# Down projections of two chunks as block products, and norm statistics from split sums of squares, in a two-layer encoder

## The chip, the cores and the metric

The program runs on one core of a Trainium2 chip. The metric is the device time of one execution in microseconds (us). Engines are named as in the profile: PE (TensorE matmuls), PEld (its weight loads), DVE (VectorE), ACT (ScalarE), POOL (GpSimd) and SP (SyncE, which issues the loads of weights). PE ran at its upper level of 2.4 GHz through the whole profiled execution (mean granted clock 0.998).

## What is computed

Two layers over two batches of 256 tokens with shared weights, so every product has 512 token columns. Cut to what matters:

```
h = x + 0.5 * swiglu(rmsnorm(x), ffn1_wg, ffn1_wu, ffn1_wd)
u = rmsnorm(h); p = u @ w_in
h = h + concat(retention(p), diff_attention(p)) @ w_out
h = h + 0.5 * swiglu(rmsnorm(h), ffn2_wg, ffn2_wu, ffn2_wd)
x = rmsnorm(h)

swiglu(x, wg, wu, wd) = (silu(x @ wg) * (x @ wu)) @ wd
```

The model width is 1024 (8 tiles of 128), the inner width of a feed-forward block 2816 (22 tiles), and the combined projection w_in has 28 tiles. All of it is float32.

## The kernel before

**Three matmuls for one product.** Each float32 operand is split into a rounded part and a remainder, both in the format that PE takes at full rate, and a product is the sum hi*hi + hi*lo + lo*hi. Helper `three` issues the three matmuls (lines 693 to 695). For weights, ACT makes the rounded part (a copy into `w_hi`) and POOL the remainder (`raw - w_hi`, into `w_lo`).

**A feed-forward block (FFN).** There are four: two in each layer. Its 22 inner tiles come in chunks of 8, 8 and 6 (`CHUNKS`). The first two tiles are plain products ("classic", 512 columns at a time) and run while the operand mixtures of the others are made. The remaining 20 are "fast": gate and up projection of one tile together form a 2x2 block product (two halves of the width by two batches), which a Strassen-Winograd scheme does in seven products p1 to p7 instead of eight. A fast tile is 7 x 4 x 3 = 84 matmuls of 256 columns. PE takes them in the order p1, p6, p2, p5, p7, p4, p3.

**What a fast tile asks of the other engines.** The weights of a tile land as two 512 KB blocks (gate and up). POOL then does, for tile i+1 or i+2: the remainder of the gate (`lo_gate`, 1024 elements per partition, line 596), two differences of blocks (`differences`, 512 each, lines 606 and 608; the second ends with the signal `t13_done`), the remainder of the differences (`lo_differences`, 1024, line 615) and of the block b22 (`lo_b22`, 512, line 623). Between `differences` and `lo_differences` of a tile stands ACT: on `t13_done` it copies one difference to PSUM (`copy_t1`, line 1135) and then rounds both (`hi_differences`, line 1117), and only then can POOL go on. From the copy DVE makes the sum t2 (`sum_t2`, line 1602), ACT rounds it, DVE takes its remainder (`lo_t`, line 1613), and PE can start p6 of that tile. POOL's order in the loop over tiles is

```
lo_differences(l, f, c, i + 1)
lo_b22(l, f, c, i + 1)
lo_gate(l, f, c, i + 2)
differences(l, f, c, i + 2)
```

DVE also puts the seven products together (lines 1620 to 1650), scales by the norm factor, multiplies gate and up (1656 to 1665), and takes the remainder of the result (`lo_gated`, 1594); ACT does SiLU (1158) and the rounding (1162).

**Down projections.** After each chunk come eight plain products of 512 columns (`down_part`), one for each tile of the width, accumulated over the tiles of the chunk; DVE adds half of each to `h` (`add_output`, line 1548). In this stage POOL has only the remainders of the down weights to do (line 587) and then opens the next chunk: `lo_gate`, `differences` and so on for its first two tiles stand behind the down weights in POOL's order.

**Norms and the attention part.** A norm factor comes from a sum of squares over partitions: DVE adds the squares of the 8 tiles into `acc`, PE multiplies them with a matrix of ones in float32 (`statistic`, line 806, and lines 1070 and 1072 at a layer's end), and ACT makes the factor by a logarithm and an exponential (lines 1188 and 1191). The attention part runs in steps of one projection each (`STEPS`, 5.4 us of PE). In each, DVE takes the projection over from PSUM (`take_over`, line 1957), and PE may start projection t (from 5 on) only when t-1 take-overs are done (`proj_free`). The first four projections are the retention gates `rg`, on which ACT runs SiLU. The decay tables and the attention's scalar functions (`layer_functions`, four parts, small DVE operations on 8 columns and some on 384 columns) are computed during the down projections of the second chunk of a layer's first FFN, on DVE between its additions to `h`.

**Layer end.** At the end of the first layer the final norm's factor is made before the next layer's opening, and `scale_h` (line 1552, one operation on 512 columns for each tile of `h`) runs between the additions of the next layer's first down projections.

Every engine runs its instructions in the written order and waits on semaphores.

Of the kernel before, what the change touches and what calls it, by code (L numbers as in the profile page):

```python
# [35 lines left out]
P = 128  # L36
# [40 lines left out]
def tiles_in(c):  # L77
    return range(CLASSIC if c == 0 else 0, CHUNKS[c])


def place(c, i):
    return i - tiles_in(c)[0]


def fast_index(f, c, i):
    return f * FAST + sum(len(tiles_in(b)) for b in range(c)) + place(c, i)


def down_unit(f, c, k):
    return E_FFN[f] + E_DOWN + KD * c + k  # L90


RAW_AT, TILES_OF = {}, []
for _f in range(2):
    for _e in range(2 * CLASSIC):
        RAW_AT["e", E_FFN[_f] + _e] = _e % 2
    TILES_OF += [UT] * (2 * CLASSIC)
    for _c in range(len(CHUNKS)):
        for _i in tiles_in(_c):
            for _w in range(2):  # L100
                RAW_AT["t", fast_index(_f, _c, _i), _w] = 2 * (1 - place(_c, _i) % 2) + _w
        for _k in range(KD):
            RAW_AT["e", down_unit(_f, _c, _k)] = 2 * (1 - _k // 2 % 2) + _k % 2
        TILES_OF += [CHUNKS[_c]] * KD
# [79 lines left out]
FUNCTIONS_AFTER = (0, 1, 2, 4)  # L184
BIAS_STEPS = [(0, 0), (0, KD - 1), (1, KD - 1)]


def build(nc, x, w_gu, w_dn, w_p, w_o, par, lam_vec, table, one_hot, cossin, rel, ident_in, centre_in, y):
    with ExitStack() as ctx:
# [21 lines left out]
        decay = sb("decay", [P, HEADS, WIN])  # L211
# [21 lines left out]
        with ExitStack() as ffn_only:  # L233
            def sb_ffn(name, shape, dt=F32):
# [10 lines left out]
            u43 = sb_ffn("u43", [P, 2, SEQ])  # L245


        s1 = sb("s1", [P, 2, T])
# [12 lines left out]
                s4[:, :, :].rearrange("p a (j k) -> p a j k", j=QT)]  # L261
        NEG_LAM, Q_GAIN, SUB_GAIN = (lam[:, i:i + 1] for i in (2, 3, 4))
# [6 lines left out]
        one_hot_rows = decay[0:32, :, :].rearrange("p a b -> p (a b)")[:, 0:LINE]  # L269
        table_rows = decay[0:32, 2, 0:HEADS]  # L270
# [7 lines left out]
        down = [banks[2], banks[3]]  # L278
        prod = {1: banks[0][:, 0:SEQ], 2: banks[1][:, 0:SEQ], 6: banks[1][:, SEQ:T], 5: banks[4][:, 0:SEQ],
# [6 lines left out]
        next_sq = [banks[4], banks[5]]  # L286
        first_sq = [banks[4], banks[5], banks[7], banks[3]]
# [32 lines left out]
        par_in = signal("par_in", 16 * 5)  # L320
# [52 lines left out]
        out_done = signal("out_done", KD * (2 * len(CHUNKS) + 1))  # L373
# [114 lines left out]
        def _(sp):  # L488
# [17 lines left out]

            def opening():
# [9 lines left out]
            def load_ffn(l, f):  # L517
# [46 lines left out]
        def _(pool):  # L564
# [61 lines left out]
            def chunk_opening(l, f, c):  # L626
# [3 lines left out]
                if c == 0:  # L630
                    lo_gate(l, f, c, i + 1)
# [1432 lines left out]
```

## Time and profile before

| what | value |
|---|---|
| three runs, median (lowest to highest) | 1898.19 us (1897.99 to 1898.59) |
| the profiled execution's own time | 1898.53 us |
| its span (first to last instruction) | 1896.7 us |
| PE busy | 1879.3 us, 99% |
| PEld busy | 1673.4 us, 88% |
| POOL busy | 1206.0 us, 64% |
| DVE busy | 1143.2 us, 60% |
| ACT busy | 910.6 us, 48% |
| chain that ended last: PE / POOL / DVE / ACT | 88% / 6% / 2% / 2% |
| DMA | 186.46 MB, 98 GB/s over the span |

Busy time of PE counts the pipelined length of each matmul, so 99% says only that PE almost always had one in flight. What a stage costs PE is read from the distance between starts, which the view of windows gives as time over number of matmuls.

### The profile page before, as it was taken

To read this page: it belongs to the slowest core of one execution; us is meant where nothing else is said; L and a number is where in the kernel's file an instruction comes from. 1 tells how busy PE (TensorE), PEld (TensorE's weight loads), DVE (VectorE), ACT (ScalarE), POOL (GpSimd) and SP (SyncE) were. 2 spreads that over 40 slices of the span, in tenths; PEclk is the share of its full clock that TensorE was granted. 3 is DMA by queue.
4 is the path that set the end of the run, shared out by engine and by line. 5 is a ranking of instruction groups with operands and counts; after the bars stand their busy time and mean duration, and the time that the engine had idled before them with its cause. 6 is when DMAs were issued, how large, how long until landed. Compare 5 with 4: busy or idle time off the path is not lost.

```text
span 1896.7 us, 29712 instructions
## 1 busy us (share of the span) xinstructions
PE 1879.3 (99%) x11518; PEld 1673.4 (88%) x11518; DVE 1143.2 (60%) x1865; ACT 910.6 (48%) x1505; POOL 1206.0 (64%) x814
## 2 busy tenths in 40 slices
PE   9999999999999999999999999999999999999997
PEld 7989989878888989989889898998778889899896
DVE  7727657438756745727676476663587477366273
ACT  7525445456425534524565254445564365255252
POOL 6867767555435767857468576765554377678582
PEclk9999999999999999999999999999999999999999
DMA  4333323232223232332224223223222133324231
GB/s 157 137 99 125 134 84 112 78 100 67 67 67 111 90 112 90 106 97 105 83 101 157 73 106 112 89 90 111 78 67 78 46 111 112 111 90 134 67 110 69
DMA packets 54999, 186.46 MB, mean 98 GB/s; under 512 B 6440, under 2 KB 7976, under 8 KB 54860
## 3 DMA queue, kind: packets, MB, share of 16 engines
q1 hardware_dynamic: 53136, 181.61, 28.7%
q10 hardware_dynamic: 1724, 2.96, 0.5%
q8 instruction: 92, 1.51, 0.3%
q14 instruction: 47, 0.39, 0.1%
HBM read 182.44 MB, written 3.15 MB: 98 GB/s over the span
## 4 chain that ended last, share of the span: by engine, by line
PE 88%; POOL 6%; DVE 2%; ACT 2%; issue 1%; DMA 0%; SPq 0%; DVEq 0%; ACTq 0%; POOLq 0%
PE bank L693 17%; PE bank L695 17%; PE bank L694 17%; PE pair L693 9%; PE pair L695 9%; PE pair L694 9%; POOL w_lo L596 2%; PE pair L988 1%; POOL w_lo_x L615 1%; POOL w_lo L615 1%; PE pair L1012 1%; PE bank L973 1%; PE bank L1024 1%; PE bank L731 1%; PE bank L740 1%
## 5 line engine op out<-in xcount | busy, mean ns | idle before, releaser
L587 POOL TENSOR_TENSOR w_lo<-raw,w_hi 128x512 fp32r<-128x512 f32 (+1 forms) x240 | 314.8, 1336 | 382.5 <-ACT w_hi L1091 382.2
L693 PE MATMUL bank<-hg_hi,w_hi 128*128 128x256 f32 (+1 forms) x1396 | 447.1, 320 | 0.7 <-DVE bank L1581 0.7
L694 PE MATMUL bank<-hg_lo,w_hi 128*128 128x256 f32 (+1 forms) x1396 | 441.4, 316 | 0.0
L695 PE MATMUL bank<-hg_hi,w_lo 128*128 128x256 f32 (+1 forms) x1396 | 441.2, 316 | 0.0
L693 PEld LDWEIGHTS bank<-hg_hi,w_hi 128*128 128x128 f32 x1396 | 264.8, 190 | 22.1 <-issue 3.9
L694 PEld LDWEIGHTS bank<-hg_lo,w_hi 128*128 128x128 f32 x1396 | 265.0, 190 | 18.2 <-issue 1.2
L695 PEld LDWEIGHTS bank<-hg_hi,w_lo 128*128 128x128 f32 x1396 | 265.1, 190 | 17.6
L1091 ACT ACTIVATE w_hi<-raw 128x1024 fp32r<-128x1024 f32 (+1 forms) x120 | 124.2, 1035 | 262.2 <-PE bank L695 124.6
L1548 DVE SCALAR_TENSOR_TENSOR h<-pair,h 128x512 f32<-128x512 f32 x100 | 68.9, 690 | 258.6 <-PE pair L695 258.5
L693 PE MATMUL pair<-a_hi,w_hi 128*128 128x512 f32 x440 | 172.7, 393 | 1.9 <-issue 1.3
L695 PE MATMUL pair<-a_hi,w_lo 128*128 128x512 f32 x440 | 171.7, 390 | 0.0
L694 PE MATMUL pair<-a_lo,w_hi 128*128 128x512 f32 x440 | 171.3, 389 | 0.0
L615 POOL TENSOR_TENSOR w_lo_x<-raw,w_hi_x 128x1024 fp32r<-128x1024 f32 x40 | 96.4, 2411 | 88.1 <-ACT w_hi_x L1117 88.1
L693 PE MATMUL bank<-mix_hi,w_hi_x 128*128 128x256 f32 x480 | 135.9, 283 | 1.8 <-DVE u L1626 1.0
L615 POOL TENSOR_TENSOR w_lo<-raw_x,w_hi 128x1024 fp32r<-128x1024 f32 x40 | 96.5, 2411 | 63.0 <-ACT w_hi L1117 63.0
L693 PE MATMUL bank<-mix_hi,w_hi 128*128 128x256 f32 x480 | 135.3, 282 | 0.5 <-DVE w_lo L1613 0.4
L1158 ACT ACTIVATE bank<-bank 128x512 f32<-128x512 f32 x88 | 51.1, 581 | 175.8 <-DVE bank L1656 175.8
L695 PE MATMUL bank<-mix_hi,w_lo_x 128*128 128x256 f32 x480 | 135.3, 282 | 0.0
L694 PE MATMUL bank<-mix_lo,w_hi 128*128 128x256 f32 x480 | 135.1, 281 | 0.0
L694 PE MATMUL bank<-mix_lo,w_hi_x 128*128 128x256 f32 x480 | 134.9, 281 | 0.0
L695 PE MATMUL bank<-mix_hi,w_lo 128*128 128x256 f32 x480 | 134.5, 280 | 0.0
L596 POOL TENSOR_TENSOR w_lo<-raw_x,w_hi 128x1024 fp32r<-128x1024 f32 x40 | 96.3, 2408 | 17.8 <-ACT w_hi L1108 17.8
(292 smaller groups left out, 4904.0 us busy)
## 6 DMA issues: line engine op xcount, KB each, us to landing
raw<-in_w_gu SPq DMA_DIRECT2D x96, 512.0 KB, 3.7
raw_x<-in_w_gu SPq DMA_DIRECT2D x80, 512.0 KB, 4.1
raw<-in_w_p SPq DMA_DIRECT2D x56, 512.0 KB, 3.5
raw_x<-in_w_dn SPq DMA_DIRECT2D x32, 512.0 KB, 3.8
raw<-in_w_dn SPq DMA_DIRECT2D x32, 512.0 KB, 3.6
raw<-in_w_o SPq DMA_DIRECT2D x16, 512.0 KB, 3.4
raw_x<-in_w_dn SPq DMA_DIRECT2D x16, 384.0 KB, 3.4
raw<-in_w_dn SPq DMA_DIRECT2D x16, 384.0 KB, 3.5
```

The costliest lines, as they stand in the source:

```text
L587: ins = pool.tensor_tensor(columns(lo_[:, part, :]), source[:, part.start * P:part.stop * P], columns(hi[:, part, :]).bitcast(F32), ALU.su ...
L596: pool.tensor_tensor(columns(lo_), raw_tiles(RAW_AT["t", m, 0], UT), columns(hi).bitcast(F32), ALU.subtract).then_inc(g_lo, 1)
L615: pool.tensor_tensor(columns(lo_).rearrange("p (a b) -> p a b", a=2), both, columns(hi).rearrange("p (a b) -> p a b", a=2).bitcast(F32), A ...
L693: pe.matmul(out, hi[:, 0, :], m_hi, start=first, stop=False)
L694: pe.matmul(out, hi[:, 0, :], m_lo, start=False, stop=False)
L695: return pe.matmul(out, lo_[:, 0, :], m_hi, start=False, stop=last)
L731: pe.matmul(outs[s], w_hi[:, s, k, :], hg_hi[:, k, :], start=k == 0, stop=False)
L740: pe.matmul(outs[s], w_hi[:, s, k, :], hg_lo[:, k, :], start=False, stop=False)
L973: last = pe.matmul(o_diff[:, b * SEQ:(b + 1) * SEQ], v[:, b * QT + kt, hd_n, :], a_t[:, kt, :], start=kt == 0, stop=kt == QT - 1)
L1091: act.activation(columns(hi), raw_tiles(RAW_AT["e", e], TILES_OF[e]), ACT.Copy).then_inc(hi_done, 1)
L1158: act.activation(gated, gated, ACT.Silu).then_inc(silu_done, 1)
L1548: dve.scalar_tensor_tensor(out=h[:, k, :], in0=product, scalar=half, in1=h[:, k, :], op0=ALU.mult, op1=ALU.add).then_inc(h_ready, 1)
```

## The change

Chunks 0 and 1 of every FFN (`PAIRED = 2`) no longer end in plain down products. Two output tiles of such a chunk together form a 2x2 block product (even and odd tiles of the chunk by two batches), done with the same seven products p1 to p7 and by the same code as a fast tile. An FFN is now a list of 28 blocks (`BLOCKS`): 6 tiles, 4 output pairs, 8 tiles, 4 pairs, 6 tiles; then come the eight plain down products of the last chunk. The gated tiles of a paired chunk go into the mixtures that the block product needs (`s14_h`, `s14_l`, `s2_h`, `s2_l`, a new set of buffers); for these chunks the up half is not scaled by the norm factor, and the output pair is scaled instead (`pair_outputs`). The first pair of a chunk has its own order of products (`opening_pair`: p1, p7, then three quarters of p2, p5, p3, p6, then the last quarters, p4), because the chunk's last tiles come late.

The sums of squares are split too: ACT rounds the total (`norm_high`), DVE takes the remainder (`norm_low`), and PE multiplies both at full rate (`norm_matmuls`); the first norm of all and the last stay in float32. Their buffers are those of s2. At the first layer's end the statistic and its factor move into the next layer's opening. The decay table now shares its place with the FFN's buffers, so `layer_functions` moves into the attention part: part 0 ahead of the steps, parts 1 to 3 behind steps 0, 2 and 4 (`FUNCTIONS_AT`). `scale_h` moves into blocks 2 to 9 of the second layer's first FFN (`former_output`).

The diff, cut to its core:

```diff
+PAIRED = 2
+JS = UT // 2
+BLOCKS = []
+for _c in range(len(CHUNKS)):
+    BLOCKS += [("t", _c, _i) for _i in range(0 if _c else CLASSIC, CHUNKS[_c])]
+    if _c < PAIRED:
+        BLOCKS += [("d", _c, _q) for _q in range(KD // 2)]
+NB = len(BLOCKS)
...
-FUNCTIONS_AFTER = (0, 1, 2, 4)
+FUNCTIONS_AT = {0: 1, 2: 2, 4: 3}
...
+            s2_h = sb_ffn("s2_h", [P, JS, SEQ], F32R)
+            s2_l = sb_ffn("s2_l", [P, JS, SEQ], F32R)
+        decay = sb("decay", [P, HEADS, WIN])
...
+        norm_hi, norm_lo = (t[:, :, :].rearrange("p (a b) t -> p a (b t)", b=2) for t in (s2_h, s2_l))
...
@@ POOL @@
+            def lo_s2(l, f, c, j):
+                n = mixture_index(f, c, j)
+                pool.wait_ge(s2_hi, at(s2_hi, l, n + 1))
+                pool.tensor_tensor(s2_l[:, j, :], even[:, 0:SEQ], s2_h[:, j, :].bitcast(F32), ALU.subtract)\
+                    .then_inc(s2_lo, 1)
...
+                for b in range(NB):
+                    kind, c, i = BLOCKS[b - 1] if b else ("", 0, 0)
+                    if kind == "t" and c < PAIRED and i % 2:
+                        lo_s2(l, f, c, i // 2)
+                    if b + 1 < NB:
+                        lo_differences(l, f, b + 1)
+                        lo_b22(l, f, b + 1)
+                    if b == 0:
+                        lo_s2(l, f, 0, 0)
+                    if b + 2 < NB:
+                        lo_gate(l, f, b + 2)
+                        differences(l, f, b + 2)
+                    elif b + 2 == NB:
+                        lo(l, down_unit(f, 0))
+                for k in range(1, KD):
+                    lo(l, down_unit(f, k))
...
@@ PE @@
+            def norm_matmuls(l, n, buffer):
+                pe.wait_ge(norm_lo_done, at(norm_lo_done, l, n + 1))
+                pe.matmul(stat, ones_r[:, :], norm_hi[:, buffer, :], start=True, stop=False)
+                return pe.matmul(stat, ones_r[:, :], norm_lo[:, buffer, :], start=False, stop=True)
...
+                for b in range(NB):
+                    if first_pair(b):
+                        opening_pair(l, f, b)
+                        continue
+                    p1(l, f, b)
+                    p6(l, f, b)
...
@@ ACT @@
+                if kind == "t":
+                    silu(l, f, c, i)
+                copy_p1(l, f, b)
+                if not first_pair(b):
+                    hi_t4(l, f, b)
+                if paired and i % 2 == 0:
+                    copy_even(l, f, c, i)
+                if kind == "t":
+                    hi_gated(l, f, c, i)
+                if first_pair(b):
+                    hi_t4(l, f, b)
+                if paired and i % 2:
+                    hi_s14(l, f, c, i // 2)
+                    hi_s2(l, f, c, i // 2)
...
+                if b + 1 < NB:
+                    copy_t1(l, f, b + 1)
+                    hi_differences(l, f, b + 1)
+                    hi_t2(l, f, b + 1)
+                    hi_b22(l, f, b + 1)
+                    if b + 2 < NB:
+                        hi_gate(l, f, b + 2)
...
+                norm_high(l, 0)
                 factor(l, stat_index("mix"), rms[:, :], 1.0, rms_ready)
+                layer_functions(l, 0)
...
                             act.preload_act_table_set("natural_log_exp_and_others")
+                            layer_functions(l, 2)
...
@@ DVE @@
+            def gated_mixtures(l, f, c, i):
+                j = mixture_index(f, c, i // 2)
...
+                dve.tensor_tensor(even[:, 0:SEQ], even[:, 0:SEQ], gated[:, SEQ:T], ALU.subtract).then_inc(s2_done, 1)
...
+                dve.tensor_tensor(s14[:, 0:SEQ], gated[:, SEQ:T], even[:, SEQ:T], ALU.add).then_inc(s1_done, 1)
...
+                dve.tensor_tensor(s14[:, SEQ:T], gated[:, 0:SEQ], even[:, 0:SEQ], ALU.add).then_inc(s4_done, 1)
...
+                for out in (gated, odd_out):
+                    dve.scalar_tensor_tensor(out=out, in0=out, scalar=0.5, in1=norm(f), op0=ALU.mult, op1=ALU.mult)\
+                        .then_inc(out_scaled, 1)
...
+                    dve.tensor_tensor(h[:, k, :], out, h[:, k, :], ALU.add).then_inc(h_ready, 1)
...
+                if l and f == 0 and 2 <= b < 2 + KD:
+                    scale_h(l - 1, b - 2)
...
+                norm_low(l, 0)
+                layer_functions(l, 0)
                 dve.wait_ge(rms_ready, at(rms_ready, l, 2))
...
+                    if t in FUNCTIONS_AT:
+                        layer_functions(l, FUNCTIONS_AT[t])
```

**How the change moves instructions.** On POOL, at the end of the first chunk of the first FFN, before (`w_lo<-raw` with 512 elements and line 587 are remainders of down weights, lines 596 to 623 the work for a fast tile):

```order
L608 TENSOR_TENSOR raw<-raw 128x512
L615 TENSOR_TENSOR w_lo_x<-raw,w_hi_x 128x1024
L623 TENSOR_TENSOR w_lo_x<-raw,w_hi_x 128x512
L587 TENSOR_TENSOR w_lo<-raw_x,w_hi 128x512 x4
L587 TENSOR_TENSOR w_lo<-raw,w_hi 128x512 x4
L587 TENSOR_TENSOR w_lo_x<-raw_x,w_hi_x 128x512 x4
L587 TENSOR_TENSOR w_lo<-raw,w_hi 128x512 x2
L587 TENSOR_TENSOR w_lo_x<-raw,w_hi_x 128x512 x2
L596 TENSOR_TENSOR w_lo<-raw_x,w_hi 128x1024
```

and in the changed kernel at the same place (L676 is the remainder of the mixture s2, L662 that of the differences, L669 of b22, L644 of the gate half, L654 and L656 the two differences):

```order
L676 TENSOR_TENSOR s_l<-a_t,s_h 128x256
L662 TENSOR_TENSOR w_lo_x<-raw,w_hi_x 128x1024
L669 TENSOR_TENSOR w_lo_x<-raw,w_hi_x 128x512
L644 TENSOR_TENSOR w_lo<-raw_x,w_hi 128x1024
L654 TENSOR_TENSOR raw_x<-raw_x 128x512
L656 TENSOR_TENSOR raw_x<-raw_x 128x512
L662 TENSOR_TENSOR w_lo<-raw_x,w_hi 128x1024
L669 TENSOR_TENSOR w_lo<-raw_x,w_hi 128x512
L644 TENSOR_TENSOR w_lo<-raw,w_hi 128x1024
```

The down weights no longer have a stretch of their own on POOL: the five operations of a fast tile go on unbroken through the output pairs, and behind every second paired tile one operation on 256 columns is added.

On DVE, at the start of the attention part of the first layer, before (`rg<-bank,rms` is a take-over):

```order
L1522 SCALAR_TENSOR_TENSOR hg_lo<-h,pr,hg_hi 128x512
L1533 TENSOR_TENSOR acc<-bank,acc 128x512
L1957 TENSOR_TENSOR rg<-bank,rms 128x512 x2
L1858 TENSOR_TENSOR cs<-cs,rms 128x512 x2
L1957 TENSOR_TENSOR rg<-bank,rms 128x512 x2
L1957 TENSOR_TENSOR dkq<-bank,rms 128x512 x2
```

and in the changed kernel, from the middle of part 1 of the functions on (`lg` are its 8-column values, `decay` the tables of part 2):

```order
L2054 SCALAR_TENSOR_TENSOR lg<-lg 128x8 x6
L2057 SCALAR_TENSOR_TENSOR lg<-lg 128x8
L2060 TENSOR_SCALAR lg<-lg 128x8
L2062 SCALAR_TENSOR_TENSOR lg<-lg 128x8
L2206 TENSOR_TENSOR rg<-bank,rms 128x512
L2105 TENSOR_TENSOR cs<-cs,rms 128x512 x2
L2206 TENSOR_TENSOR rg<-bank,rms 128x512
L2068 TENSOR_SCALAR decay<-o_r,lg 128x384
L2071 SCALAR_TENSOR_TENSOR decay<-o_d,lg,decay 128x384
```

Fourteen small operations now stand between the first take-over and the second, and eight on 384 columns (two of them shown) between the third and the fourth.

On DVE, in block 3 of the second layer's first FFN, in the changed kernel (L1763 is the remainder of t2, L1758 the sum t4, L1811 and L1814 the last two block sums of the block before; before the change the same `h<-h,fin_gain,rms` stood between additions to `h` in the down stage):

```order
L1754 TENSOR_TENSOR bank<-bank,raw_x 128x512
L1799 TENSOR_TENSOR u<-bank,u 128x512
L1805 TENSOR_TENSOR up<-bank,u 128x256
L1763 TENSOR_TENSOR w_lo<-bank,w_hi 128x512
L1758 TENSOR_TENSOR bank<-bank,raw_x 128x512
L1703 SCALAR_TENSOR_TENSOR h<-h,fin_gain,rms 128x512
L1811 TENSOR_TENSOR bank<-bank,u 128x256
```

The scaling of `h` has moved out of the down stage into eight blocks in which POOL has its five operations to do.

## Rows read from the trace of the kernel before

**Rows 1.** Windows of PE: stretch; length, PE busy (matmuls); clock; DMA share; GB/s

```profile
86.40:96.89 10.49, 10.26 (x86) 1.00 0.42 152
96.90:141.39 44.49, 44.34 (x195) 1.00 0.28 88
141.39:221.30 79.91, 79.91 (x674) 1.00 0.35 123
...
96.90:325.73 228.83, 228.53 (x1563) 1.00 0.32 109
674.79:685.16 10.37, 10.25 (x86) 1.00 0.42 153
```

**Rows 2.** Timeline of POOL, first FFN: start, length, operation, idle time before and releaser

```profile
76.36 2.39 POOL L615 TENSOR_TENSOR w_lo<-raw_x,w_hi 128x1024 fp32r<-128x1024 f32 x1 [1.70 <-ACT w_hi L1117]
...
83.88 1.29 POOL L608 TENSOR_TENSOR raw<-raw 128x512 f32<-128x512 f32 x1
86.86 2.39 POOL L615 TENSOR_TENSOR w_lo_x<-raw,w_hi_x 128x1024 fp32r<-128x1024 f32 x1 [1.69 <-ACT w_hi_x L1117]
```

**Rows 3.** Timeline of ACT, the same stretch

```profile
85.20 0.60 ACT L1135 ACTIVATE bank<-raw 128x512 f32<-128x512 f32 x1 [2.81 <-POOL raw L608]
85.74 1.04 ACT L1117 ACTIVATE w_hi_x<-raw 128x1024 fp32r<-128x1024 f32 x1
```

**Rows 4.** Timeline of DVE, the same stretch

```profile
85.83 0.70 DVE L1602 TENSOR_TENSOR bank<-bank,raw 128x512 f32<-128x512 f32 x1 [1.83 <-ACT bank L1135]
...
88.82 0.42 DVE L1647 TENSOR_TENSOR bank<-bank,u 128x256 f32<-128x256 f32 x1
```

**Rows 5.** Timeline, opening of the second FFN

```profile
633.04 2.42 POOL L615 TENSOR_TENSOR w_lo_x<-raw,w_hi_x 128x1024 fp32r<-128x1024 f32 x1 [4.58 <-ACT w_hi_x L1117]
...
640.58 1.29 POOL L608 TENSOR_TENSOR raw_x<-raw_x 128x512 f32<-128x512 f32 x1
```

**Rows 6.** Timeline of PE and of ACT, end of the first layer

```profile
947.49 1.02 PE L1070 MATMUL bank<-acc,ones 128*128 128x512 f32 x2
...
949.65 0.80 PE L731 MATMUL bank<-hg_hi,w_hi 128*128 128x512 f32 x1
...
954.24 0.67 ACT L1188 ACTIVATE rms<-bank,eps 128x512 f32<-128x512 f32 x1
```

**Rows 7.** Timelines of DVE, POOL and ACT, attention part of the first layer

```profile
372.59 1.29 DVE L1957 TENSOR_TENSOR rg<-bank,rms 128x512 f32<-128x512 f32 x2 [10.32 <-ACT rms L1191]
373.79 3.33 DVE L1858 TENSOR_TENSOR cs<-cs,rms 128x512 f32<-128x512 f32 x2
...
382.13 0.69 DVE L1957 TENSOR_TENSOR rg<-bank,rms 128x512 f32<-128x512 f32 x1 [4.28 <-PE bank L695]
387.57 0.69 DVE L1957 TENSOR_TENSOR dkq<-bank,rms 128x512 f32<-128x512 f32 x1 [4.75 <-PE bank L695]
...
384.51 1.28 ACT L1414 ACT_TABLE_LOAD   x1
...
373.58 5.93 POOL L587 TENSOR_TENSOR w_lo<-raw,w_hi 128x512 fp32r<-128x512 f32 x4 [5.64 <-ACT w_hi L1091]
```

**Rows 8.** Timelines of DVE and POOL, functions of the first layer, second chunk

```profile
236.20 1.17 DVE L1809 SCALAR_TENSOR_TENSOR lg<-lg 128x8 f32<-128x8 f32 x6
...
241.94 0.42 DVE L1823 TENSOR_SCALAR decay<-o_r,lg 128x384 f32<-128x384 f32 x1
242.40 0.62 DVE L1826 SCALAR_TENSOR_TENSOR decay<-o_d,lg,decay 128x384 f32<-128x384 f32 x1
...
253.50 2.24 DVE L1837 SCALAR_TENSOR_TENSOR lam<-lam,pr 128x1 f32<-128x1 f32 x1
...
253.19 2.53 POOL L596 TENSOR_TENSOR w_lo<-raw_x,w_hi 128x1024 fp32r<-128x1024 f32 x1
```

**Rows 9.** Timelines of DVE and POOL, first down stage of the second layer

```profile
1068.83 1.54 DVE L1552 SCALAR_TENSOR_TENSOR h<-h,fin_gain,rms 128x512 f32<-128x512 f32 x1
...
1069.90 1.62 POOL L608 TENSOR_TENSOR raw_x<-raw_x 128x512 f32<-128x512 f32 x1
```

More of the change, by code:

```diff
@@ L62, with index, first_pair, mixture_index @@
 KH = KD // 2
+PAIRED = 2
+JS = UT // 2
 E_DOWN = 2 * CLASSIC
-E_FFN2 = E_DOWN + KD * len(CHUNKS) + PROJ_TILES + KD
+E_ATT = E_DOWN + KD
+E_OUT = E_ATT + PROJ_TILES
+E_FFN2 = E_OUT + KD
 E_FFN = (0, E_FFN2)
-E_ATT = E_DOWN + KD * len(CHUNKS)
-E_OUT = E_ATT + PROJ_TILES
 UNITS = E_FFN2 + E_ATT
 DOWN_SLOT = (0, 1, 2, 3, 4, 5, 3, 4)
-SLOT_AFTER_DOWN = {0: 0, 1: 1, 2: 2, 3: 6, 4: 7, 5: 5}
 FAST_SLOTS = ((0, 1, 2), (3, 4, 5))
 CLASSIC_SLOT = (0, 1, 2, 5)
[L77 to L90, printed above, removed]
+BLOCKS = []
[4 more added lines that the diff above has]
+NB = len(BLOCKS)
+def index(f, b):
+    return f * NB + b
+def first_pair(b):
+    return BLOCKS[b][0] == "d" and BLOCKS[b][2] == 0
+def mixture_index(f, c, j):
+    return (f * PAIRED + c) * JS + j
+def down_unit(f, k):
+    return E_FFN[f] + E_DOWN + k
 RAW_AT, TILES_OF = {}, []
@@ L97 @@
     TILES_OF += [UT] * (2 * CLASSIC)
[L98 to L104, printed above, removed]
+    for _b in range(NB):
+        for _w in range(2):
+            RAW_AT["t", index(_f, _b), _w] = 2 * (1 - _b % 2) + _w
+    for _k in range(KD):
+        RAW_AT["e", down_unit(_f, _k)] = 2 * (1 - _k // 2 % 2) + _k % 2
+    TILES_OF += [CHUNKS[-1]] * KD
     if _f == 0:
@@ L364, in build @@
-        unscaled = signal("unscaled", 2 * FAST)
+        p_done = {q: signal(f"p{q}_done", 2 * NB) for q in range(1, 8)}
+        g_hi = signal("g_hi", 2 * NB)
+        g_lo = signal("g_lo", 2 * NB)
+        t1_done = signal("t1_done", 2 * NB)
+        t13_done = signal("t13_done", 2 * NB)
+        t13_hi = signal("t13_hi", 2 * NB)
+        t13_lo = signal("t13_lo", 2 * NB)
+        b22_hi = signal("b22_hi", 2 * NB)
+        b22_lo = signal("b22_lo", 2 * NB)
+        t1_copied = signal("t1_copied", 2 * NB)
@@ L842, in classic_tiles, with fast_product @@
                     product(gate_up[1][s - 2], CLASSIC_SLOT[s], hg_hi, hg_lo, KD).then_inc(gu_done, 1)
-            def fast_product(q, w, half, m_hi, m_lo):
-                for k in range(KH):
-                    last = three(prod[q], (w, KH * half + k), m_hi[:, k, :], m_lo[:, k, :], k == 0, k == KH - 1)
-                last.then_inc(p_done[q], 1)
+            def fast_product(q, w, half, m_hi, m_lo, ks=range(KH), out=None):
+                for k in ks:
+                    last = three(prod[q] if out is None else out, (w, KH * half + k), m_hi[:, k, :], m_lo[:, k, :], k == 0, k == KH - 1)
+                if ks[-1] == KH - 1:
+                    last.then_inc(p_done[q], 1)
             def blocks_of(rows, half):
@@ L1128, in copy_t1, with hi_b22 @@
+            def hi_b22(l, f, b):
+                raw_wait(l, ("t", index(f, b), 1))
+                slot_free(l, f, b, 2, 3)
+                hi, _ = w_tiles(FAST_SLOTS[b % 2][2], KH, KH)
+                act.activation(columns(hi), raw_block(b, 1, 1), ACT.Copy).then_inc(b22_hi, 1)
+            def copy_t1(l, f, b):
+                m = index(f, b)
                 act.wait_ge(t13_done, at(t13_done, l, m + 1))
@@ L1380, in next_chunk @@
-            def next_chunk(l, f, c, k):
-                if k == 5:
-                    hi_gate(l, f, c, 0)
-                    hi_differences(l, f, c, 0)
-                elif k == 6:
-                    copy_t1(l, f, c, 0)
-                    hi_b22(l, f, c, 0)
-                elif k == 7:
-                    hi_t2(l, f, c, 0)
-                    hi_gate(l, f, c, 1)
+                for b in range(NB):
+                    block_slot(l, f, b)
+                c, n = len(CHUNKS) - 1, CHUNKS[-1]
@@ L2014 @@
         for c, n in enumerate(CHUNKS):
-            w_dn[:, f, c, :, :, 0:n] = down[:, :, :, j:j + n]
+            ks = [*range(0, n, 2), *range(1, n, 2)] if c < PAIRED else [*range(n)]
+            w_dn[:, f, c, :, :, 0:n] = down[:, :, :, [j + k for k in ks]]
             j += n
```

856 lines of the change are left out of this document (489 added, 367 removed).

## The prediction

> **What bounds the kernel now.** The summary of engines gives PE 99% busy and the chain that ended last 88% on PE, so I first asked what one unit of PE's work costs, then what in each stage could make PE wait. The windows of PE answer the first [rows 1]. Eight fast tiles take 79.91 us, so a tile of 84 matmuls takes 9.99 us, or 118.9 ns a matmul; a chunk's eight plain down products take 44.49 us, so two of them 11.12 us. All three hold PE at 2.4 GHz throughout.
>
> The second answer is in the sixth tile of the first FFN, the last ahead of a down stage: 10.49 us instead of 9.99, and 10.37 in the second FFN [rows 1]. In the timeline of POOL the same five operations come once in a tile, and between two of its remainders of differences lie 86.86 - 76.36 = 10.50 us [rows 2]. POOL works 8.8 us of these (2.39, 1.29, 2.41, 1.29, 1.29) and waits 1.69 us, with ACT as the releaser: ACT sat idle for 2.81 us until the second difference was there, and then needs 0.54 us until its second operation starts and 1.04 us for that one [rows 3]. So POOL and ACT form a **loop of 10.50 us a tile**, slower than PE's 9.99. The down stages hide it: there POOL has only the small remainders of the down weights, opens the next chunk ahead of need, and then loses 0.5 us of that lead a tile; the eight tiles at 9.99 us [rows 1] show that the lead outlasts a chunk. Only the first chunk, which opens without a down stage in front, shows the loop's period, at its end.
>
> **The change part by part.** *Blocks.* In each FFN 22 blocks (8 pairs and 14 tiles) now follow the sixth tile without a break. On PE alone they need 22 x 9.99 = 219.8 us; the same work took 228.83 us [rows 1]. So PE's own gain is 9.0 us an FFN, 36 in four. But the down stages in which POOL got ahead are gone: every block, pairs too, asks POOL for the same five operations, and the sixth tile shows that the lead is used up by then. The added remainder of s2 (256 columns; half of a 512-column 1.29, about 0.7 us) falls into POOL's wait of 1.69 us and so costs nothing; without that cover it would cost 0.7 us in 7 blocks. I take 22 x 10.50 = 231.0 us, **+2.2 us an FFN, +8.7 in four**. The ends are 9.99 a block (-36) and 10.8 (+35), if some 0.3 us of ACT's added rounding gets into the loop.
>
> *DVE and ACT in a block.* A paired tile adds about 0.6 us to DVE (one product of 512 columns and three of 256, about 0.70 + 3 x 0.42, for two of 512 columns) and 0.4 to 0.95 to ACT; their idle times in the slot are 1.83 [rows 4] and 2.81 us [rows 3]. A pair's two scalings and two additions (4 x 0.69) replace a tile's four operations. I take nothing, covered by that idle time; without it, up to 0.5 us a block for 22 blocks. In the first pair of a chunk the last mixtures come late and PE may lag 1.3 to 2.5 us; since PE is 0.5 us a block faster than the loop, it catches up before the loop needs it: nothing, at most 8 x 2 = 16 us.
>
> *Openings.* In the opening of the second FFN POOL goes without a gap from 633.04 to 641.87 [rows 5]. One remainder of s2 (0.7) now stands in that run, and ACT's and DVE's mixtures of the second classic tile (about 0.4) beside it: **+1.1 us, +4.4 in four** (bounds 0 and 2 each).
>
> *Statistics.* In split form a statistic is two matmuls of 0.23 us (44.49/192 [rows 1]); at the layer's end two of the float32 form took 2.16 us (947.49 to 949.65 [rows 6]). PE only gets earlier to a wait for ACT and DVE there, so I count nothing, except ahead of the attention part, where PE goes on: half of 2.16 less 0.46, 0.6 us a layer. In the second layer the logarithm and the exponential (0.67 each [rows 6]) move into the opening chain of ACT: **+1.3**.
>
> *The scaling of h.* It has two operands in SBUF. Beside POOL one took 1.54 us, and the POOL operation behind it 1.62 instead of 1.29 [rows 9]. Eight of them now run beside a POOL that sets the pace: 8 x 0.33 = **+2.6** (bounds: 0 if each falls into POOL's wait, and 8 x 0.7 = 5.6).
>
> *The attention part.* In down stages the functions stood where DVE had time and POOL was often idle. Now they stand between take-overs for which PE waits. Their price alone: fourteen small operations at about 0.2 us (1.17 for six), 2.8 us; eight on 384 columns at 0.42 and 0.62, 4.2 us [rows 8]. Beside POOL they get longer: the single element of lam took 2.24 us, from 253.50 until POOL's 2.53 us were over [rows 8], and two 512-column products took 3.33 us beside four POOL operations that took 5.93 [rows 7], where two take-overs took 1.29.
>
> The Trainium skill, on its page "SBUF — State Buffer", section "Who interferes with whom", has it that a DVE instruction with two SBUF inputs contends with a GpSimd instruction that reads SBUF, and that one with at most one SBUF input outside the two-port modes does not. By that rule DVE operations with a PSUM operand keep their length beside POOL and only the moved operations pay; the lam row agrees. If no operation were held up, the attention term below would be about 8 us and the sum 1921; with the rule it stays as below.
>
> I count from take-over 0, which ends at 373.3 [rows 7]. Until POOL's run ends at 379.5, four of the fourteen small operations get through, one behind each POOL operation; the other ten bring take-over 1 to about 382. The two products (1.3) and take-over 2 end at about 384. The eight operations then take between 4.2 us and, by the ratio of the two products (3.33 for 1.3), over 10; I take 8. So take-over 3 ends at about 392.4. PE needs it for projection 5, which it starts at 387.0, just ahead of the take-over of projection 4 at 387.57 [rows 7]: a stall of about 5.3 us. Behind take-over 3 on ACT are queued a SiLU (0.6), the table load (1.28 [rows 7]), four exponentials of 384 columns (about 0.45 each, three quarters of the 0.60 for 512 [rows 3]) and a rounding of weights (1.04), then POOL with two remainders and that of the first key square (2.55 and 1.29): 401.0. PE, which has one projection of 5.4 us (382.13 to 387.57) to do from 392.4, arrives at 397.8: 3.2 us more. Less the 0.6, **8 us a layer, +16 in both** (bounds 4 and 11 a layer).
>
> Sum: 1898.5 (the profiled execution's own time) + 8.7 + 4.4 + 1.3 + 2.6 + 16 = 1931.5. The median of the runs lies 0.3 below that execution, so I predict **1931 us**.
>
> **The rivals.** *Attention is covered (1915).* The loop binds as above, but the functions run in DVE's gaps (before, DVE waited 4.28 us for PE ahead of take-over 3 [rows 7]). For it: DVE had 4 to 5 us idle in every such step. Against: take-overs 1 to 3 must all come within 14 us, and they get 7 us of new work. 1931 - 16 = 1915.
>
> *DVE or the first pairs bind (1947).* In each of eight chunks' first pairs PE's lag of 2 us stays, because the order there waits for mixtures that DVE makes last. Against: PE's margin of 0.5 us a block. 1931 + 16 = 1947.
>
> *PE sets the pace (1862, faster).* If POOL's wait for ACT gets 0.51 us shorter, from 1.69 to 1.18, a block comes down to PE's 9.99 and all of the 36 us come through: 1898 - 36 = 1862, or 1878 with the attention's loss. The place is the step from the second difference to ACT's second operation (0.54 + 1.04 [rows 3]); were the difference's copy done by another engine or behind the rounding, this would decide it. Against: the diff leaves `copy_t1` ahead of `hi_differences`, and the 10.49 of the sixth tile was measured with this order.
>
> *Nothing measurable (1898).* The loop's period comes out at 10.2, halfway, and the losses cancel the gain.
>
> **How the numbers follow.** Chances: forecast 0.48, attention covered 0.21, first pairs 0.15, PE sets the pace 0.10, nothing 0.06. A difference under 0.2% (3.8 us) can't be told from none in this kernel. So faster 0.10, same 0.06, slower 0.84. The forecast's own range, from the bounds on scaling, openings and attention, is 1918 to 1944. The range of 8 in 10 takes in the covered attention with openings at their lower end (1909) and the lagging pairs (1949).
>
> **What would show it.** In the changed profile the remainder of differences (line 662) should have about 1.7 us of idle time before it, released by ACT, and a period of 10.5 us through pairs and tiles alike; the 22 blocks should take 231 us of PE, with PE's waits on remainders of the weights or mixtures. The added remainder of s2 (line 676) should lie inside that wait. In the attention part PE should stand about 5 us ahead of projection 5 and about 3 ahead of the first key statistic. The scalings of `h` should take longer than the 0.70 us of other DVE operations on 512 columns [rows 4]. Blocks of 10.0 us would refute the loop; no gap in the attention part, the second term; and gaps of over 1 us in each first pair that are not made up would put the loss on DVE.

## The result and the profile after

The changed kernel takes **1930.63 us** (median of 4 runs, 1930.48 to 1931.54) against 1898.28 us in the same comparison: ratio 1.0169, 95% interval 1.0157 to 1.0182. It is 32 us slower; the forecast was 1931. Its profiled execution took 1930.61 us, with a span of 1928.8.

The loop first. Windows of PE in the changed kernel: stretch; length, then busy time (matmuls) of PE, PEld, DVE, ACT and POOL; clock; DMA share; GB/s. The rows are the sixth tile and the 22 blocks behind it of the first FFN, then the 22 blocks of the third (the second layer's first) and of the fourth.

```profile
87.69:98.19 10.50, 10.24 (x87) 10.04 (x86) 8.07 (x17) 5.75 (x11) 8.61 (x5) 1.00 0.30 102
98.19:329.48 231.29, 224.97 (x1851) 220.92 (x1850) 172.31 (x329) 119.11 (x198) 192.82 (x118) 1.00 0.32 109
...
1050.02:1284.66 234.64, 225.14 (x1851) 220.93 (x1850) 177.55 (x334) 119.48 (x198) 195.01 (x118) 1.00 0.30 99
1651.55:1882.76 231.21, 224.95 (x1850) 220.90 (x1849) 172.31 (x329) 119.11 (x198) 192.76 (x118) 1.00 0.30 101
```

Before, this work took 228.83 us [rows 1]; 231.0 was forecast and 231.2 to 231.3 measured in three FFNs. The timelines of POOL and ACT show the loop inside a pair (start, length, operation, idle time before and its releaser):

```profile
140.75 2.41 POOL L662 TENSOR_TENSOR w_lo<-raw_x,w_hi 128x1024 fp32r<-128x1024 f32 x1 [1.70 <-ACT w_hi L1230]
...
148.28 1.29 POOL L656 TENSOR_TENSOR raw<-raw 128x512 f32<-128x512 f32 x1
151.27 2.39 POOL L662 TENSOR_TENSOR w_lo_x<-raw,w_hi_x 128x1024 fp32r<-128x1024 f32 x1 [1.69 <-ACT w_hi_x L1230]
```

```profile
149.61 0.60 ACT L1247 ACTIVATE bank<-raw 128x512 f32<-128x512 f32 x1 [5.10 <-POOL raw L656]
150.15 1.04 ACT L1230 ACTIVATE w_hi_x<-raw 128x1024 fp32r<-128x1024 f32 x1
```

It is the picture of [rows 2, 3], now between output pairs: 151.27 - 140.75 = 10.52 us, of which POOL waits 1.69 while ACT, idle for 5.10 us ahead of it, does one operation after the other.

The attention part, next. DVE in the changed kernel between take-overs 0 and 3, and PE at its two waits:

```profile
376.05 0.69 DVE L2206 TENSOR_TENSOR rg<-bank,rms 128x512 f32<-128x512 f32 x1 [3.19 <-ACT rms L1323]
...
377.09 0.17 DVE L2047 TENSOR_TENSOR lg<-lg 128x8 f32<-128x8 f32 x1
377.30 1.20 DVE L2049 TENSOR_TENSOR lg<-lg 128x8 f32<-128x8 f32 x1
378.53 1.22 DVE L2051 TENSOR_SCALAR lg<-lg 128x8 f32<-128x8 f32 x1
...
383.67 0.69 DVE L2206 TENSOR_TENSOR rg<-bank,rms 128x512 f32<-128x512 f32 x1
...
386.32 1.24 DVE L2068 TENSOR_SCALAR decay<-o_r,lg 128x384 f32<-128x384 f32 x1
...
393.39 0.62 DVE L2071 SCALAR_TENSOR_TENSOR decay<-o_d,lg,decay 128x384 f32<-128x384 f32 x1
393.93 0.68 DVE L2206 TENSOR_TENSOR rg<-bank,rms 128x512 f32<-128x512 f32 x1
```

```profile
394.76 0.47 PE L741 MATMUL bank<-hg_hi,w_hi 128*128 128x512 f32 x1 [3.87 <-DVE rg L2206]
...
403.20 0.50 PE L867 MATMUL bank<-a_hi,blocks_r 128*128 128x512 f32 x1 [1.11 <-POOL a_lo L708]
```

POOL at the same time:

```profile
377.18 2.53 POOL L635 TENSOR_TENSOR w_lo<-raw,w_hi 128x512 fp32r<-128x512 f32 x2 [5.72 <-ACT w_hi L1205]
...
386.05 5.57 POOL L635 TENSOR_TENSOR w_lo<-raw,w_hi 128x512 fp32r<-128x512 f32 x4 [3.45 <-ACT w_hi L1205]
```

The eight operations of part 2 took 7.6 us (386.32 to 393.93; 8 were counted), take-over 3 ended at 394.6, and PE waited 3.87 us for it. Operations of the same form show what stretches them: a product on 8 columns takes 0.17 us (L2047, nearly all of it ahead of POOL's start) and 1.20 with POOL at work (L2049).

### The profile page after: what moved, and what is told of

Read it like the earlier page. It is cut to its first block, busy times and chain, and to the rows that moved or that the text cites. A ratio compares the mean times of both kernels' runs of the same rounds, so it can differ in the third digit from the quotient of the medians.

```text
span 1928.8 us, 33424 instructions
## 1 busy us (share of the span) xinstructions
PE 1869.6 (97%) x12668; PEld 1713.5 (89%) x12668; DVE 1370.3 (71%) x2396; ACT 1014.1 (53%) x1763; POOL 1342.1 (70%) x878
## 4 chain that ended last, share of the span: by engine, by line
PE 46%; POOL 37%; ACT 7%; DVE 5%; issue 4%; DMA 0%; ACTq 0%; POOLq 0%; SPq 0%; DVEq 0%
PE bank L741 10%; PE bank L743 10%; PE bank L742 10%; POOL w_lo L644 10%; POOL w_lo L662 5%; POOL w_lo_x L662 5%; POOL raw L654 3%; POOL raw L656 3%; POOL w_lo L669 3%; POOL raw_x L654 3%; POOL raw_x L656 2%; POOL w_lo_x L669 2%; ACT w_hi L1230 2%; PE pair L741 2%; PE pair L742 2%
## 5 line engine op out<-in xcount | busy, mean ns | idle before, releaser
L635 POOL TENSOR_TENSOR w_lo<-raw,w_hi 128x512 fp32r<-128x512 f32 (+1 forms) x192 | 252.8, 1340 | 291.9 <-ACT w_hi L1205 291.8
L662 POOL TENSOR_TENSOR w_lo<-raw_x,w_hi 128x1024 fp32r<-128x1024 f32 x56 | 134.3, 2399 | 94.3 <-ACT w_hi L1230 94.3
L662 POOL TENSOR_TENSOR w_lo_x<-raw,w_hi_x 128x1024 fp32r<-128x1024 f32 x56 | 134.5, 2403 | 83.5 <-ACT w_hi_x L1230 83.5
L1205 ACT ACTIVATE w_hi<-raw 128x1024 fp32r<-128x1024 f32 (+1 forms) x96 | 98.5, 1027 | 140.7 <-PE bank L743 124.5
L644 POOL TENSOR_TENSOR w_lo<-raw_x,w_hi 128x1024 fp32r<-128x1024 f32 x56 | 134.8, 2406 | 19.1 <-ACT w_hi L1222 19.1
L741 PE MATMUL bank<-a_hi,w_hi 128*128 128x256 f32 (+1 forms) x448 | 134.9, 301 | 11.0 <-POOL w_lo L662 11.0
L644 POOL TENSOR_TENSOR w_lo<-raw,w_hi 128x1024 fp32r<-128x1024 f32 x56 | 134.7, 2405 | 0.0
L742 PE MATMUL bank<-a_lo,w_hi 128*128 128x256 f32 (+1 forms) x448 | 133.5, 298 | 0.0
L743 PE MATMUL bank<-a_hi,w_lo 128*128 128x256 f32 (+1 forms) x448 | 133.4, 298 | 0.0
```

The costliest lines, as they stand in the source:

```text
L635: ins = pool.tensor_tensor(columns(lo_[:, part, :]), source[:, part.start * P:part.stop * P], columns(hi[:, part, :]).bitcast(F32), ALU.su ...
L644: pool.tensor_tensor(columns(lo_), raw_tiles(RAW_AT["t", m, 0], UT), columns(hi).bitcast(F32), ALU.subtract).then_inc(g_lo, 1)
L662: pool.tensor_tensor(columns(lo_).rearrange("p (a b) -> p a b", a=2), both, columns(hi).rearrange("p (a b) -> p a b", a=2).bitcast(F32), A ...
L741: pe.matmul(out, hi[:, 0, :], m_hi, start=first, stop=False)
L742: pe.matmul(out, hi[:, 0, :], m_lo, start=False, stop=False)
L743: return pe.matmul(out, lo_[:, 0, :], m_hi, start=False, stop=last)
```

## The experiments

Changes in time are given against the changed kernel's 1930.63 unless another is named. The median of the kernel before, measured again beside the experiments, moved by 0.4 us at most (1898.28 to 1898.65).

**1. The copy of the first difference no longer waits for the second.** It needs the first alone, so it can lie beside POOL's second difference.

```diff
 def copy_t1(l, f, b):
     m = index(f, b)
-    act.wait_ge(t13_done, at(t13_done, l, m + 1))
+    act.wait_ge(t1_done, at(t1_done, l, m + 1))
```

> The copy of the first difference waits for the first difference instead of the second, so it lies beside POOL's second difference and leaves the path between POOL and ACT. If that path is the loop that sets the pace, its period falls by the 0.54 us between the starts of ACT's two operations, from 10.50 to 9.96, and PE's 9.99 takes over: 22 blocks at 220 to 222 us instead of 231.2, the first six tiles about 1 us shorter, in all 1885 to 1893, and PE's waits for the remainder of t2 go with it. Rival, DVE or the first pairs bind: the blocks stay at 10.4 to 10.5 and the time within 4 us of 1930.6. Rival, both: the blocks come to about 10.2, 1905 to 1912.

Measured: 1885.84 us (1884.99 to 1888.43), 44.8 less, and 0.9935 of the kernel before (0.992 to 0.995). In its trace POOL, then ACT, then the window of the first FFN's 22 blocks:

```profile
146.68 1.29 POOL L656 TENSOR_TENSOR raw<-raw 128x512 f32<-128x512 f32 x1
149.14 2.42 POOL L662 TENSOR_TENSOR w_lo_x<-raw,w_hi_x 128x1024 fp32r<-128x1024 f32 x1 [1.17 <-ACT w_hi_x L1230]
```

```profile
146.63 0.60 ACT L1247 ACTIVATE bank<-raw 128x512 f32<-128x512 f32 x1 [2.63 <-POOL raw L654]
148.00 1.06 ACT L1230 ACTIVATE w_hi_x<-raw 128x1024 fp32r<-128x1024 f32 x1 [0.77 <-POOL raw L656]
```

```profile
99.47:320.74 221.27, 220.95 (x1851) 220.07 (x1850) 173.07 (x326) 121.17 (x196) 193.87 (x119) 1.00 0.32 115
```

The copy now starts beside L656 instead of behind it, and POOL waits 1.17 us instead of 1.69. Most blocks come down from 10.50 to PE's 9.99 us; the first pairs do not (10.78 and 10.54), so that the 22 take 221.3. POOL and DVE do the same work as before in less time. So neither the amount of POOL's work nor DVE set the pace: the path over ACT did.

One rival has to be ruled out by the rows. The edit also lets the sum t2 start earlier, and its remainder (L1763) is what PE waited for most often in the changed kernel (60 waits, 18.0 us in all; 8 waits for L662, 11.0 us). But in the rows above POOL waits for ACT and ACT for POOL, and DVE stands in neither wait: the loop closes without t2, and PE's waits for t2 follow from it.

This is the rival "PE sets the pace" brought about on purpose. Its price, 1878 with the attention's loss, was 8 us too low: the 22 blocks take 221.3 to 221.7 us in three FFNs and 225.7 in the third, where the scalings are, instead of 22 x 9.99 = 219.8.

**2. The remainder of s2 twice.** A line that computes `s2_l` a second time stands behind the first (POOL, all but the opening's).

> The remainder of s2 is computed twice by POOL in all paired tiles but the opening's, 7 in each FFN, 0.72 us of POOL work more each. If POOL's period is set by the path over ACT, two of them (1.4 us) still fit into its wait of 1.69 us: 1929 to 1934. Rival, the sum of POOL's work sets the pace: 4 x 7 x 0.72 = 20 us more, 1951.

Measured: 1930.49 us (1929.97 to 1931.3), no difference. POOL in that kernel (its lines 678 and 681 are the two remainders, 663 is 662):

```profile
170.71 0.74 POOL L678 TENSOR_TENSOR s_l<-a_t,s_h 128x256 fp32r<-128x256 f32 x1
171.52 0.74 POOL L681 TENSOR_TENSOR s_l<-a_t,s_h 128x256 fp32r<-128x256 f32 x1
172.44 2.41 POOL L663 TENSOR_TENSOR w_lo_x<-raw,w_hi_x 128x1024 fp32r<-128x1024 f32 x1 [0.18 <-ACT w_hi_x L1235]
```

Both lie in the wait, and 0.18 us of it is left. In the first pairs PE comes 0.8 us later with the second remainder (12.7 us instead of 11.9) and makes it up in the next blocks. So the added remainder costs nothing in the loop, as the prediction had it, and this cover is shown and not only argued.

**3. The functions spread.** Part 1 goes ahead of the wait for the norm factor; the decay tables go one head a step.

```diff
-factor(l, stat_index("mix"), rms[:, :], 1.0, rms_ready)   # ACT
 layer_functions(l, 0)
+factor(l, stat_index("mix"), rms[:, :], 1.0, rms_ready)
...
 layer_functions(l, 0)                                     # DVE
+layer_functions(l, 1)
+layer_functions(l, 4)
 dve.wait_ge(rms_ready, at(rms_ready, l, 2))
...
-if t in FUNCTIONS_AT:
-    layer_functions(l, FUNCTIONS_AT[t])
+if 4 <= t < 4 + HEADS:
+    layer_functions(l, 2, t - 4)
+if 6 <= t < 6 + HEADS:
+    layer_functions(l, 3, t - 6)
```

> The 8-column functions stand ahead of the wait for the norm factor, where DVE is idle, and the decay tables go one head a step behind steps 4 to 7, with their exponentials a step later and the last scaling two steps later. If the functions between take-overs made PE's two waits in the attention part (4.0 and 1.3 us a layer above the usual distance), both go: 1920, or 1921 to 1923 where some of it comes back in a later step. Rival, PE would have waited there for weights or the norm factor: less than 3 us gained, 1928 or more.

Measured: 1918.39 us (1916.65 to 1919.84), 12.2 less. Here part 1 runs on DVE beside an idle POOL (0.17 us an operation again), and PE has no wait in the stretch in which both had stood:

```profile
376.27 0.17 DVE L2049 TENSOR_TENSOR lg<-lg 128x8 f32<-128x8 f32 x1
376.47 0.17 DVE L2051 TENSOR_SCALAR lg<-lg 128x8 f32<-128x8 f32 x1
```

```profile
386.00:401.00 15.00, 15.00 (x66) 12.11 (x65) 3.02 (x5) 8.75 (x12) 10.24 (x8) 1.00 0.42 140
```

From the start of an FFN's first fast tile to that of the next, over the attention part, it takes 593.2 us instead of 600.1 in the first layer (34.56 to 634.63 there), and 598.2 instead of 605.1 in the second: 6.9 us a layer. That is more than the 5.3 (4.0 and 1.3) that were expected: PE's time at the lower clock behind the stall, which hid a part of the second wait (last section), went with it. In this profile the program's beginning, ahead of the first fast tile, was 2.5 us longer (37.09 against 34.56), and it was so in experiment 1 too (37.20); the other profiles had 34.2 to 34.6. In these two PE waited 1.2 us for DVE's remainder of `hg` at its first products (0.2 in the changed kernel), and from 0.4 and 1.0 us later on the granted clock was 0.50 for 3.4 us, where all other profiles have 1.00. Experiment 7 holds both edits and has neither, so it does not come from the edits. What made DVE late there was not tried, and it bounds how exactly experiments 1 and 3 can be read from their totals.

**4. The early copy in the kernel before.** The edit of experiment 1, on line 1128 of the kernel before.

> The same early copy in the kernel before. If the loop was hidden there except in the fifth and sixth tile of each FFN's first chunk, only their excess over 9.99 goes: 0.97, 0.38, 1.03 and 0.42 us in the four, 2.8 in all: 1895.4, between 1893 and 1897. Rival, the copy's place matters for PE in every tile: 1880 or less.

Measured: 1895.64 us (1895.24 to 1896.28) against 1898.65: ratio 0.9984, interval 0.9975 to 0.9993. The loop was there before the change as well, but it cost only what the last two tiles of the first chunks showed. The same edit is worth 3 us where down stages let POOL get ahead, and 45 us where nothing does.

**5. The scalings of h in POOL's wait.**

```diff
+SCALE_AT = (1, 2, 3, 4, 5, 7, 8, 9)
...
-                if l and f == 0 and 2 <= b < 2 + KD:
-                    scale_h(l - 1, b - 2)
+                if l and f == 0 and b in SCALE_AT:
+                    scale_h(l - 1, SCALE_AT.index(b))
```

with the call ahead of `sum_t2` instead of behind `sum_t4`, and none in the first pair (block 6).

> The scalings of h stand ahead of the sum t2, where DVE waits for ACT's copy and POOL is about to wait for ACT too, in blocks 1 to 5 and 7 to 9, and none in the first pair. The 22 blocks of the second layer's first FFN take 234.6 us where the other three take 231.2. If the scalings cost this by colliding with POOL, most of 3.4 us goes and the time is 1926.5 to 1928. Rival, an operation of DVE costs it wherever it stands: 1930 to 1931.

Measured: 1927.58 us (1927.07 to 1928.43), 3.05 less; the 22 blocks of that FFN take 232.40 us instead of 234.64, and its first six fast tiles 64.42 instead of 65.27. First DVE and POOL in the changed kernel, then in this one (its lines have one number more):

```profile
1031.01 0.97 DVE L1703 SCALAR_TENSOR_TENSOR h<-h,fin_gain,rms 128x512 f32<-128x512 f32 x1
1031.39 1.74 POOL L669 TENSOR_TENSOR w_lo<-raw_x,w_hi 128x512 fp32r<-128x512 f32 x1
```

```profile
1025.93 1.77 DVE L1704 SCALAR_TENSOR_TENSOR h<-h,fin_gain,rms 128x512 f32<-128x512 f32 x1
1025.85 1.30 POOL L657 TENSOR_TENSOR raw_x<-raw_x 128x512 f32<-128x512 f32 x1
...
1031.21 1.29 POOL L670 TENSOR_TENSOR w_lo<-raw_x,w_hi 128x512 fp32r<-128x512 f32 x1
```

The scaling itself got longer here, 1.77 us instead of 0.97, and yet cheaper: it waits for POOL's difference and then runs while POOL waits for ACT. In the changed kernel it made a POOL operation take 1.74 instead of 1.30 us, and POOL is in the loop.

**6. The opening's remainder of s2 on DVE instead of POOL.**

```diff
-                    if b == 0:
-                        lo_s2(l, f, 0, 0)       # POOL
...
                 if b == 0:
                     lo_s14(l, f, 0, 0)
+                    lo_s2(l, f, 0, 0)           # DVE
```

> The opening's remainder of s2 (256 columns) is done by DVE behind the remainder of s14 instead of by POOL. If its 0.72 us on POOL is most of what each opening lost (1.1 us), the first six tiles get shorter by 0.7 us in each FFN: 1927.5 to 1928.5. Rival, the opening's loss comes from ACT's and DVE's mixtures: 1930 or more.

Measured: 1929.58 us (1928.56 to 1929.84), 1.05 less, so a third of what was expected. POOL in the first opening of the changed kernel, then of this one:

```profile
45.40 2.39 POOL L662 TENSOR_TENSOR w_lo_x<-raw,w_hi_x 128x1024 fp32r<-128x1024 f32 x1 [2.94 <-ACT w_hi_x L1230]
...
49.01 0.74 POOL L676 TENSOR_TENSOR s_l<-a_t,s_h 128x256 fp32r<-128x256 f32 x1
49.71 2.39 POOL L644 TENSOR_TENSOR w_lo<-raw_x,w_hi 128x1024 fp32r<-128x1024 f32 x1
...
56.60 2.41 POOL L662 TENSOR_TENSOR w_lo<-raw_x,w_hi 128x1024 fp32r<-128x1024 f32 x1 [1.70 <-ACT w_hi L1230]
```

```profile
45.05 2.39 POOL L662 TENSOR_TENSOR w_lo_x<-raw,w_hi_x 128x1024 fp32r<-128x1024 f32 x1 [2.94 <-ACT w_hi_x L1228]
...
48.65 2.59 POOL L644 TENSOR_TENSOR w_lo<-raw_x,w_hi 128x1024 fp32r<-128x1024 f32 x1
...
55.74 2.42 POOL L662 TENSOR_TENSOR w_lo<-raw_x,w_hi 128x1024 fp32r<-128x1024 f32 x1 [1.70 <-ACT w_hi L1228]
```

From one L662 to the next it is 11.20 us, and here 10.69: POOL gains 0.51 of the 0.74, as L644 takes 2.59 us beside DVE's added operation instead of 2.39. The first six tiles get 0.4 to 0.7 us shorter in each FFN, and part of that is lost again behind them (22 blocks at 231.4 to 231.7 in three FFNs instead of 231.2 to 231.3). So POOL's remainder is a part of the opening's loss. The other part shows in the first of these rows: POOL waits 2.94 us for ACT there, and before the change it was 0.48 less:

```profile
44.78 2.39 POOL L615 TENSOR_TENSOR w_lo_x<-raw,w_hi_x 128x1024 fp32r<-128x1024 f32 x1 [2.46 <-ACT w_hi_x L1117]
```

That ACT's and DVE's mixtures make this longer wait stays argued.

**7. The three gains together** (experiments 1, 3 and 5).

> The early copy, the spread functions and the scalings in the wait together. The early copy alone stands at 1885.8. With PE setting the pace, the functions' 6.9 us a layer (between the starts of the FFNs in the profiles) come off as before, 13.8, and of the scalings some 3 us: 1868 to 1871. Rival, the two gains lie on waits that the early copy has opened elsewhere (first pairs, openings): 1875 to 1882.

Measured: 1868.35 us (1868.25 to 1868.53), ratio to the kernel before 0.9841 (0.9828 to 0.9855). It beats both kernels. The 22 blocks of the first FFN (those of the others take 221.2, 222.5 and 221.6 us):

```profile
96.65:317.84 221.19, 220.89 (x1851) 220.08 (x1850) 173.32 (x326) 121.10 (x196) 193.78 (x119) 1.00 0.34 115
```

## Why the prediction held, and where its terms were off

**Blocks: right.** The forecast was +8.7 us in four FFNs, by a period of 10.50 us. The 22 blocks took 2.46, 2.41, 5.81 and 2.38 us more than 228.83; with 2.4 for the third too, 9.7. The remaining 3.4 there are the scalings. Experiment 1 shows that it is the path over ACT, by taking 0.54 us from it.

**First pairs: nothing, as forecast.** PE does lag in them, and makes it up. Windows of the changed kernel, from the first pair of the first FFN on:

```profile
98.19:110.12 11.93, 10.52 (x87) 10.11 (x86) 8.71 (x17) 7.70 (x14) 10.21 (x7) 1.00 0.28 91
110.12:120.47 10.35, 10.22 (x87) 10.05 (x86) 8.83 (x19) 4.47 (x7) 8.43 (x6) 1.00 0.29 102
120.47:130.46 9.99, 9.99 (x87) 9.99 (x85) 6.92 (x13) 3.98 (x7) 8.08 (x6) 1.00 0.30 107
130.46:140.43 9.97, 9.97 (x87) 9.97 (x86) 6.86 (x15) 3.96 (x7) 8.38 (x5) 1.00 0.38 130
```

Against the loop's 10.50 PE is 1.43 us late after the first and 0.24 us late after the fourth of these blocks (42.24 against 42.0). Where PE sets the pace there is nothing to make it up with: with the early copy the first pair of that FFN takes 10.78 us, which is 0.8 for good. That is most of why the three together gain 30 us and not 36: their 22 blocks gain 28.9 in the four FFNs.

**Openings: right in kind, mis-sized a little.** +1.1 was forecast; 1.10, 1.11 and 1.36 us is what the first six tiles took more in the first, second and fourth FFN (63.63, 61.43 and 61.72 against 62.53, 60.32 and 60.36). Its make-up, 0.7 of POOL and 0.4 beside it, is what POOL's rows show in the first opening (11.20 us between two L662 where 10.50 stood, and the wait longer by 0.48); experiment 6 took back 0.4 to 0.7 us. It is lead lost to the loop: with the early copy in both kernels the first six tiles of the second and the fourth FFN differ by only 0.1 us (60.03 and 60.04 in experiment 1, 59.93 both times in experiment 4).

**Second layer's opening: right as a net.** The first two fast tiles there take 2.8 us more, and the stretch ahead of them, from the second FFN's start, 1.5 us less once the 3.5 of its blocks and opening are taken off: +1.4, beside the 1.3 of the text. But the text had the saved statistics at nothing, and there it failed: their matmuls at the layer's end and in that opening took 3.4 us between starts before, a wait of 0.6 for ACT included, and take 0.9 now. Against that PE waits 0.9, 1.6 and 0.9 us for DVE (L1732, L1763, L1789) ahead of the first two fast tiles and in them. Between starts that is 3.9 us more than before. Two terms of some -2.5 and +3.9 lay behind the 1.3, so the number is luck. That it is the logarithm and the exponential on ACT that make DVE late was not tried.

**Scalings: mis-sized.** 0.33 us each was forecast from [rows 9], +2.6 in all. A colliding POOL operation took 0.44 us more, eight of them 3.5. The loss is larger, 4.3 us: the 22 blocks of that FFN take 3.4 more than those of the others, and its first six tiles 0.9 more than in experiment 5. Where the 0.8 beyond the eight collisions arises was not taken apart. Experiment 5 got 3.05 back; in two blocks a difference on POOL (L657) still took 1.63 us there.

**Attention: mis-sized.** The step "8 us a layer" had a stall of 5.3 us ahead of projection 5 and one of 3.2 ahead of the first key statistic. Measured were 4.0 (a distance of 4.25 us between starts, less 0.23) in both layers and, at the statistic, 1.3 us in the first and 0.4 in the second, beside what the last section tells of the clock. Everything there came later than counted, as the FFN ahead of it was longer: take-over 0 ended at 376.7 instead of 373.3, 3.4 us, and PE was done with projection 4 at 390.7 instead of 387.0, 3.7 us. Against that, take-over 1 ended at 384.4, only 2.4 us behind the counted 382: the fourteen small operations were counted 1 us too long. The eight operations were counted right to 0.4. Experiment 3 puts the functions' cost at 6.9 us a layer. The saving was mis-sized too: 0.6 stood for one statistic, half of a stretch of 2.16 us that holds a wait of 0.59 for ACT. Measured between starts, each of the two statistics of a layer went from 0.87 to 0.47 us, 0.8 a layer. From the end of the first FFN to the second's first fast tile it takes 6.1 and 6.3 us more than before, 12.4 where 16 stood.

The sum, measured stage by stage: 9.7 blocks, 4.8 openings with 0.9 of the scalings in them, 1.4 the second layer's opening, 3.4 scalings in the blocks, 12.4 attention, 0.5 beginning and end: 32.2 us. That the total came out at 1931 is in part luck: the attention term was 3.6 too large and the others 3 us too small. Two side sums of the text do not come out: with 8 us of attention in place of 16 the sum is 1923 and not 1921, and the lower bounds add up to 1916 and not 1918.

On the Trainium skill's page "SBUF — State Buffer", section "Who interferes with whom": the rows bear out its rule for two SBUF inputs (0.17 and 1.20 us for one form), and also its list of operations that can enter the two-port modes, which names `tensor_scalar`: L2051, with one SBUF input, took 1.22 us beside POOL and 0.17 in experiment 3. That nothing holds the moved functions up is refuted with it. That an operation under way keeps the other engine out is seen from both sides in experiment 5.

## What to carry to other kernels

A producer loop over two engines that is slower than the consumer can stay unseen for as long as some other stage lets it run ahead; look for the place where the lead is used up (here the sixth tile), and price a change that removes the other stage by that period. In such a loop the first thing to shorten is the wait in it, not the work: one semaphore was worth 45 us, and doubling an operation in the wait cost nothing. An operation that collides with another engine belongs where that engine waits, even if it gets longer there itself.

## What was not expected of the hardware

After its stall in the attention part PE did not come back at its level for long. Windows of the changed kernel, the stall, the six matmuls behind it and the stretch after them:

```profile
390.50:394.76 4.26, 0.40 (x2) 0.03 (x1) 4.16 (x7) 0.11 (x1) 1.13 (x1) 1.00 0.59 207
394.76:396.22 1.46, 1.46 (x6) 1.21 (x7) 0.45 (x1) 1.44 (x2) 0.00 (x0) 1.00 0.00 0
396.22:399.61 3.39, 3.39 (x9) 2.62 (x8) 1.66 (x5) 3.38 (x7) 0.23 (x1) 0.50 0.00 0
399.61:401.93 2.32, 2.32 (x11) 1.71 (x9) 0.00 (x0) 0.85 (x2) 2.32 (x3) 0.99 0.01 4
```

For 3.39 us the granted clock was 0.50, the level of 1.2 GHz, and a 512-column matmul took 427 ns from start to start instead of 227: eight of them, 1.6 us. Here it cost nothing by itself, as PE would have waited for the key's remainder at 403.15 anyway: 1.3 + 1.6 = 2.9 us is what it would have stood without the lower clock, close to the 3.2 of the forecast. In the second layer, behind the same stall, projection 5 began at the lower level and had 0.50 for its first 5.45 us; it lost 2.6 us so, and PE then stood only 0.4 us at the statistic. In experiment 3, without the stall, the clock stays at 1.00 in both stretches, and in the kernel before from 6.4 us on until 6 us ahead of its end.
